# An encoder block on eight cores: input weights stored in load blocks, a two-part modulation, and q, k and v for two token groups in turn

## The edit

The host stores w_ada, the q, k, v, gate and Fourier weights and w_na in the order in which they are loaded, so that a partition's piece is 4 KB (w_ada) or more in memory instead of 1 or 2 KB. Shift and scale are computed and applied for channels 0 to 511 when w_ada's blocks 0 and 2 are there, and then for the other half. x tiles 4 to 7 wait for the second half of the q weights (before: for the last block of w_ada), and k and v weights wait for tile 7. The order of projections is now q of groups 0 and 1, k of both, v of both, then group 2 with the fold, then group 3.

```diff
@@ phase_a_steps
-    groups = [["q0", "q1", "q2", "k0", "q3", "k1", "v0", "k2", "v1", "k3", "v2", "v3"],
-              [kind + str(idx) for kind, idx in fold], [kind + str(idx) for kind, idx in qkv], last]
-    order = [(g, name) for g, names in enumerate(groups) for name in names]
+    order = [(g, kind + str(idx)) for kind in "qkv" for g in range(2) for idx in range(4)]
+    order += [(2, kind + str(idx)) for kind, idx in fold] + [(3, name) for name in last]
...
     for q, t in due:
-        put(ahead(t - 8.5), "S", 2 * q)
-        put(ahead(t - 7.5), "S", 2 * q + 1)
-        put(ahead(t - 6.5), "L", q)
-        put(ahead(t - 5.5), "D", q)
+        if q < 4:
+            put(4, "S", 2 * q)
+            put(4, "S", 2 * q + 1)
+            put(4, "L", q)
+            put(4, "D", q)
+            put(4, "B", q, 0)
+            put(4, "B", q, 1)
+            continue
+        e = 2 * q + 7
+        put(max(e, ahead(t - 8.5)), "S", 2 * q)
+        put(max(e + 1, ahead(t - 7.5)), "S", 2 * q + 1)
+        put(max(e + 2, ahead(t - 6.5)), "L", q)
+        put(max(e + 3, ahead(t - 5.5)), "D", q)
         if q <= 8:
-            put(ahead(t - 2.6), "B", q, 0)
-            put(ahead(t), "B", q, 1)
+            put(max(e + 4, ahead(t - 2.6)), "B", q, 0)
+            put(max(e + 6, ahead(t)), "B", q, 1)
@@ pe_program
-            for nb in range(4):
+            for nb in (0, 2, 1, 3):
                 e.wait_ge(s_wa[nb], 16)
...
-            ins.then_inc(s_mod)
+                ins.then_inc(s_mod)
...
+                            if p == 0 and kc >= 4:
+                                e.wait_ge(s_h0, kc - 3)
+                                e.wait_ge(s_h1, kc - 3)
@@ act_program
-            e.wait_ge(s_m1, 1)
-            for q in range(2):
-                for kc in range(4, 8):
-                    ins = e.activation(out=hT_own[:, kc, q * 256:(q + 1) * 256],
...
+            e.wait_ge(s_tp, 4)
+            e.wait_ge(s_m1, 2)
+            for kc in range(4, 8):
+                e.activation(out=hT_own[:, kc, 256:512], in_=bank_bf(3)[:, (kc - 4) * 256:(kc - 3) * 256], func=AF.Identity,
+                             scale=gs1[:, kc:kc + 1], bias=sh1[:, kc:kc + 1]).then_inc(s_h1)
@@ dve_program
+            for half in range(2):
+                h4, g4 = slice(4 * half, 4 * half + 4), slice(8 + 4 * half, 12 + 4 * half)
+                e.wait_ge(s_mod, 2 * half + 2)
...
+                for q in range(1 if half else 2):
+                    e.wait_ge(s_tp, 2 * q + half + 1)
+                    for kc in range(4 * half, 4 * half + 4):
+                        ins = e.tensor_scalar(out=hT_own[:, kc, q * 256:(q + 1) * 256],
...
@@ pool_program
-            for nb in range(4):
-                e.dma_start(out=wada_buf[nb], in_=wada_v[:, :, nb * 512:(nb + 1) * 512]).then_inc(s_wa[nb], 16)
+            for nb in (0, 2, 1, 3):
+                e.dma_start(out=quarters(wada_buf[nb]), in_=wada_d[nb].rearrange("c p n -> p c n")).then_inc(s_wa[nb], 16)
             for i in range(2):
-                e.dma_start(out=Wqkv[0][:, :, 256 * i:256 * i + 256],
-                            in_=win_v[:, :, 256 * i:256 * i + 256]).then_inc(s_win["qr"[i]], 16)
-            for i, kind in ((1, "k"), (2, "v")):
-                for hf in range(2):
-                    ks = slice(4 * hf, 4 * hf + 4)
-                    e.dma_start(out=Wqkv[i][:, ks, :], in_=win_v[:, ks, i * 512:(i + 1) * 512]).then_inc(s_win[kind], 16)
+                e.dma_start(out=flat(Wq[i]), in_=wq_d[i]).then_inc(s_win["qr"[i]], 16)
+            e.wait_ge(s_x[3], 32)
+            for i in range(2):
+                e.dma_start(out=flat(Wk[i]), in_=wk_d[i]).then_inc(s_win["kl"[i]], 16)
+            for hf in range(2):
+                e.dma_start(out=flat(Wv[:, 4 * hf:4 * hf + 4, :]),
+                            in_=wv_d[:, 2048 * hf:2048 * hf + 2048]).then_inc(s_win["v"], 16)
...
-                    if p == 4:
-                        e.wait_ge(s_pj, 4)
+                    if p == 12:
+                        e.wait_ge(s_xs, 8)
@@ sp_program
                 if n == 4:
-                    e.wait_ge(s_wa[3], 16)
+                    e.wait_ge(s_win["r"], 16)
```

More of the change, by code:

```diff
@@ L130, in build_program @@
     cst_d = din("cst", [128, 896], BF16)
-    wada_d = din("w_ada", [1024, 6144])
+    wada_d = din("w_ada", [12, 4, 128, 1024])
     bada_d = din("b_ada", [1, 6144])
-    win_d = din("w_in", [1024, 4096])
-    wuT_d = din("wu_t", [512, 1024])
+    wq_d = din("w_q", [2, 128, 2048])
+    wk_d = din("w_k", [2, 128, 2048])
+    wv_d = din("w_v", [128, 4096])
+    wg_d = din("w_g", [8, 128, 2048])
+    wuT_d = din("wu_t", [128, 4096])
     btab_d = din("btab", [128, 8 * BT_HEAD])
@@ L137, in build_program @@
     twb_d = din("twb", [1, 128], BF16)
-    wna_d = din("w_na", [512, 1024])
+    wna_d = din("w_na", [128, 4096])
     wfna_d = din("wfn_a", [512, 1024])
@@ L219, in V, with flat, quarters @@
             return v
+        def flat(tile):
+            return tile.rearrange("p a b -> p (a b)")
+        def quarters(tile):
+            return tile.rearrange("p (c a) b -> p c (a b)", c=4)
         def bank(k):
@@ L255, in build_program @@
         screp = V(12 * KB, [128, 8, 128], BF16)
-        wada_buf = [V((14 + i * 8) * KB, [128, 8, 512], BF16) for i in range(4)]
+        wada_buf = [V(o * KB, [128, 8, 512], BF16) for o in (14, 46, 22, 54)]
         hT_own = V(14 * KB, [128, 8, 2048], BF16)
@@ L265, in build_program @@
         btab_h = V(105 * KB, [128, 8, BT_HEAD], BF16)
-        Wqkv = [V((131 + i * 8) * KB, [128, 8, 512], BF16) for i in range(3)]
+        Wq = [V((131 + i * 4) * KB, [128, 8, 256], BF16) for i in range(2)]
+        Wk = [V((139 + i * 4) * KB, [128, 8, 256], BF16) for i in range(2)]
+        Wv = V(147 * KB, [128, 8, 512], BF16)
         xs = [V((155 + i * 2) * KB, [128, 1024], BF16) for i in range(4)]
@@ L321, in build_program @@
         s_mod, s_m1, s_vk, s_ak = sem("mod1_mm"), sem("mod1_ready"), sem("dve_own"), sem("act_own")
-        s_win = {k: sem(f"w{k}_in") for k in "qrkvw"}
+        s_win = {k: sem(f"w{k}_in") for k in "qrklvw"}
         s_ss, s_lnx = sem("x_ss"), sem("x_ln")
         s_x, s_rst, s_xs = [sem(f"x_in{i}") for i in range(4)], sem("x_rstd"), sem("xs_ready")
-        s_tp, s_tpe, s_tpa = sem("tp_done"), sem("hT_ready"), sem("hT_ready_act")
+        s_tp, s_tpe, (s_h0, s_h1) = sem("tp_done"), sem("hT_ready"), [sem("hT0_upper"), sem("hT1_upper")]
         s_pj, s_pe_ev = sem("proj_done"), sem("proj_out")
@@ L415, in pe_program @@
                     if kind in "qkvw" and p == FIRST[kind]:
[L416 to L419, removed]
+                        e.wait_ge(s_win[kind], 16 if kind in "qk" else 32)
+                    if o == 0 and idx == 2 and kind in "qk":
+                        e.wait_ge(s_win["r" if kind == "q" else "l"], 16)
+                    out = bank(1 + (p + 3) % 6)
                     hts = hT_own[:, :, o * 512:(o + 1) * 512] if o < 4 else hTh
@@ L422, in pe_program @@
                     if kind in "qk":
+                        W = (Wq if kind == "q" else Wk)[idx // 2][:, :, idx % 2 * 128:idx % 2 * 128 + 128]
                         for kc in range(8):
-                            ins = e.matmul(out[:, 0:n], lhsT=Wqkv["qk".index(kind)][:, kc, idx * 128:(idx + 1) * 128],
+                            if p == 0 and kc >= 4:
+                                e.wait_ge(s_h0, kc - 3)
+                                e.wait_ge(s_h1, kc - 3)
+                            ins = e.matmul(out[:, 0:n], lhsT=W[:, kc, :],
                                            rhs=hts[:, kc, 0:n], start=(kc == 0), stop=(kc == 7))
@@ L427, in pe_program @@
                         for kc in range(8):
-                            ins = e.matmul(out, lhsT=hts[:, kc, idx * 128:(idx + 1) * 128], rhs=Wqkv[2][:, kc, :],
+                            ins = e.matmul(out, lhsT=hts[:, kc, idx * 128:(idx + 1) * 128], rhs=Wv[:, kc, :],
                                            start=(kc == 0), stop=(kc == 7))
@@ L715, in act_program @@
                         e.wait_ge(s_bn, j - 2)
-                    e.activation(out=sq[j % 3][:, 0:n], in_=bank(1 + p % 6)[:, 0:n], func=AF.Square,
+                    e.activation(out=sq[j % 3][:, 0:n], in_=bank(1 + (p + 3) % 6)[:, 0:n], func=AF.Square,
                                  bias=bin_pp[:, bcol:bcol + 1], scale=1.0)._wait_ge(s_pj, p + 1).then_inc(s_sq)
@@ L829, in dve_program @@
             scale_x(1)
[L830 to L834, removed]
+            for half in range(2):
+                h4, g4 = slice(4 * half, 4 * half + 4), slice(8 + 4 * half, 12 + 4 * half)
+                e.wait_ge(s_mod, 2 * half + 2)
+                e.tensor_tensor(out=ppx[:, h4], in0=bank(7 - half)[:, h4], in1=bada_pp[:, h4], op=ALU.add).then_inc(s_vk)
+                e.tensor_tensor(out=ppx[:, g4], in0=bank(7 - half)[:, g4], in1=bada_pp[:, g4], op=ALU.add).then_inc(s_vk)
+                own += 2
```

(55 more changed lines are left out.)

13 lines of the change are left out of this document (2 added, 11 removed).

## What the kernel has to compute

```python
mod = silu(c) @ w_ada + b_ada          # shift1, scale1, gate1, shift2, scale2, gate2
h = rmsnorm(x, norm1_w) * (1 + scale1) + shift1
q, k, v, u, g_a, g_b = split(h @ w_in + b_in)   # 512, 512, 512, 512, 1024, 1024 columns
q, k = rmsnorm_per_head(q), rmsnorm_per_head(k)
y_na = neighbourhood_attention(q, k, v, rpb) @ w_na_out
y_fn = real(fft2(u)) @ w_fn_out + b_fn_out
x = x + gate1 * ((sigmoid(g_a) * y_na + sigmoid(g_b) * y_fn) @ w_o)
h2 = rmsnorm(x, norm2_w) * (1 + scale2) + shift2
x = x + gate2 * (square(relu(h2 @ w_mlp_in)) @ w_mlp_out)
```

## The kernel as it stood

| | |
|---|---|
| time before, median of 3 runs | 1049.33 us (1048.73 to 1050.73) |
| the profiled execution's own time | 1052.26 us |
| its span, slowest core | 1050.6 us (cores 1040.3 to 1050.6) |
| TensorE matmul busy | 951.3 us (91%) |
| VectorE, ScalarE, GpSimd busy | 473.4, 398.5, 213.4 us |
| DMA queue of GpSimd (converting) | 31856 packets, 32.25 MB, 22.0% of 16 engines |
| DMA queue of SyncE | 29408 packets, 70.56 MB, 20.6% |
| PE busy in tenths, 40 slices of 26 us | 1249998888888789999999999999999999999998 |

### Profiler output for the unedited kernel

How to read it: one execution, slowest core, us unless ns; L and a number is a source line. 1 busy time by engine, 2 the same in 40 slices (tenths; PEclk the granted TensorE clock), 3 DMA queues, 4 the chain that set the end, 5 groups by cost and what they waited for, 6 DMA issues and landing times.

```text
span 1050.6 us, 15911 instructions; the slowest of 8 cores (1040.3 to 1050.6 us)
## 1 busy us (share of the span) xinstructions
PE 951.3 (91%) x5930; PEld 480.6 (46%) x6032; DVE 473.4 (45%) x854; ACT 398.5 (38%) x648; POOL 213.4 (20%) x166
## 2 busy tenths in 40 slices
PE   1249998888888789999999999999999999999998
PEld 1114444565555644444444544444444444444443
DVE  1117756666666832222235653334433433344333
ACT  3147887766656822222246741111111111111110
POOL 3004225000100023433324371011501060000000
PEclk9969999999998999999999999999999999999999
DMA  9975926777686591100139681040404030000113
GB/s 181 171 140 113 187 92 161 132 138 175 88 159 187 152 140 41 41 21 21 41 106 228 226 190 52 0 80 21 141 1 80 1 121 1 1 1 21 80 61 160
DMA packets 61339, 103.82 MB, mean 99 GB/s; under 512 B 4304, under 2 KB 40272, under 8 KB 61264
## 3 DMA queue, kind: packets, MB, share of 16 engines
q0 software_dynamic: 31856, 32.25, 22.0%
q1 hardware_dynamic: 29408, 70.56, 20.6%
HBM read 122.45 MB, written 12.58 MB: 129 GB/s over the span
## 4 chain that ended last, share of the span: by engine, by line
PE 79%; DMA 8%; ACT 4%; DVE 4%; issue 3%; POOL 1%; another core or an unknown queue 1%; SPq 0%; DVEq 0%; ACTq 0%; POOLq 0%
PE ps_all L646 21%; PE ps_all L662 21%; PE ps_all L550 11%; PE ps_all L424 4%; PE ps_all L506 4%; DMA arena<-x 4%; DMA arena<-w_ada 3%; PE ps_all L596 3%; PE ps_all L593 3%; PE ps_all L428 3%; PE ps_all L624 3%; ACT arena L736 2%; PE ps_all L461 2%; PE ps_all L570 1%; DVE arena L948 1%
## 5 line engine op out<-in xcount | busy, mean ns | idle before, releaser
L646 PE MATMUL ps_all<-arena 128*128 128x512 bf16 x1004 | 222.4, 379 | 1.1
L662 PE MATMUL ps_all<-arena 128*128 128x512 bf16 x1002 | 222.1, 379 | 1.2
L800 ACT ACTIVATE arena<-ps_all 128x512 f32<-128x512 f32 x128 | 76.3, 597 | 336.3 <-PE ps_all L646 334.6
L662 PEld LDWEIGHTS ps_all<-arena 128*128 128x128 bf16 x1024 | 100.3, 98 | 120.7
L646 PEld LDWEIGHTS ps_all<-arena 128*128 128x128 bf16 x1024 | 100.0, 98 | 120.4
L1034 DVE SCALAR_TENSOR_TENSOR arena<-ps_all,arena 128x512 bf16<-128x512 f32 x128 | 88.5, 692 | 138.9 <-ACT arena L800 138.9
L1050 DVE TENSOR_TENSOR arena<-ps_all,arena 128x512 f32<-128x512 f32 x128 | 88.5, 692 | 122.4 <-PE ps_all L662 122.4
L550 PE MATMUL ps_all<-arena 128*128 128x512 bf16 x500 | 115.3, 380 | 0.6
L1134 POOL TENSOR_TENSOR arena<-arena 128x1024 bf16<-128x1024 f32 x32 | 75.4, 2364 | 114.5 <-PE ps_all L662 73.4
L736 ACT ACTIVATE arena<-ps_all 128x1280 bf16<-128x1280 f32 (+1 forms) x64 | 77.5, 1211 | 39.3 <-PE ps_all L461 38.6
L424 PE MATMUL ps_all<-arena 128*128 128x512 bf16 (+1 forms) x284 | 69.0, 387 | 20.3 <-DMA arena<-w_in 18.2
(11 more groups left out here) (110 smaller groups left out, 988.6 us busy)
## 6 DMA issues: line engine op xcount, KB each, us to landing
arena<-x SPq DMA_DIRECT2D x50, 512.0 KB, 7.9
arena<-w SPq DMA_DIRECT2D x32, 512.0 KB, 3.8
arena<-w_ada POOLq DMA_DIRECT2D x12, 1024.0 KB, 13.3
arena<-w POOLq DMA_DIRECT2D x32, 256.0 KB, 8.0
out<-arena SPq DMA_DIRECT2D x16, 512.0 KB, 2.7
arena<-w_in POOLq DMA_DIRECT2D x14, 512.0 KB, 24.2
scr_rows<-arena SPq DMA_DIRECT2D x32, 128.0 KB, 3.5
arena<-scr_rows SPq DMA_DIRECT2D x16, 256.0 KB, 3.1
```

Source lines behind the costliest of these rows:

```text
L646: ins = e.matmul(bank(n % 4), lhsT=W1q[qt % 2][:, kc, fc * 128:(fc + 1) * 128], rhs=h2T[:, kc, tb * 512:(tb + 1) * 512], start=(kc == 0), ...
L662: ins = e.matmul(bank(4 + n % 4), lhsT=aTq[i % 2][:, fc, tl * 128:(tl + 1) * 128], rhs=W2q[qt % 2][:, fc, hc], start=(fc == 0), stop=(fc = ...
L800: e.activation(out=sqf[n % 2], in_=bank(n % 4), func=AF.Square).then_inc(s_sqf)
```

## A guess before measuring

Input transfers were taken to bound the first 80 us, with TensorE mostly waiting: 19.5 us from 9.5 earlier projections, less 2 us for transposes and modulation and some for ScalarE, leaves about 16; forecast 1033 us, range 1025 to 1041.

## Measured

Change in run time: +0.55%.

The changed kernel takes 1055.08 us (median of 5 runs, 1054.17 to 1055.93), the kernel before 1049.33 us (1048.73 to 1051.05) on the same chip. The ratio is 1.0055, with a 95% interval of 1.0043 to 1.0066: slower by about 5.8 us. The forecast was 1033 us. Some executions of every kernel are slower because the cores of one die get a lower clock; the ratios here leave these out, the medians do not.

What follows compares the result with a forecast made beforehand.

Steps and rivals of the forecast that it cites:

- gain of 16 us: Whole kernel: about 16 us left after the 2 us taken back and some going into ScalarE's operations.
- The modulation weights land at 36 us, the q weights at 42, tile 7 at 49.5: Input loads at the start: estimated landings, from 39.95 us for modulation and 46.43 for the first q weights before.
- the forecast of 29 to 26 us: Modulation weight load: its cost falls from about 29 to 26 us of all DMA engines.
- The first four q blocks end near 52 us: First q projections on TensorE: start at about 40.5 us instead of 46.4, four done near 52.
- TensorE waits about 2 us for the second group's transposes, and four more q end at 62: After the first four q: a wait of about 2 us, four more q until 62, then k weights already landed.
- At 71.4 us 12.5 projections are done: TensorE at 71.4 us: about 12.5 projections done instead of 3.
- The gain of 19.5 us: The 9.5 additional projections done by 71.4 us, at about 2.05 us each with their sums.
- ScalarE's three operations for each q and k block take a little back: Sixteen q and k blocks in a row: some of the saving goes into ScalarE, leaving about 16 us.
- From 71 us on TensorE is nearly continuous, so what is saved reaches the end: After 71.4 us: TensorE nearly continuous, so time saved earlier should reach the kernel's end.
- The strongest way to the other side: x of the third group delays the k weights: Shared DMA engines: k weights late, TensorE waits near 75 us at lowered clock, 1053 us; chance of slower 0.03.

## Looking back

### Why the prediction was wrong

The main cause of the slower time is the new order of work, with the places that it gives to the preparation of later tokens (square sums, root, scaling, transposes). With the order and these places put back, and everything else as changed, the kernel took 1043.72 us, 0.9945 (0.9924 to 0.9966) of the kernel before; with them it took 1.0055 (1.0043 to 1.0066). They cost 11.5 us, more than the rest of the change gains.

Half of that comes from one detail. The change adds earliest places (2q + 7) to its steps. They move the square sums of x tiles 8 to 11, the third group of 512 tokens, from steps 9, 10, 14 and 15 to steps 15 to 18, at the end of sixteen q and k blocks. TensorE then reaches the transposes of this group before their input is scaled, ahead of v projections that were ready. It waits 4.4 us for the first of them and goes on at a lowered clock (0.83 in 100 to 120 us). With those earliest places alone taken away the kernel took 1047.64 us, 1.0001 (0.9980 to 1.0022) of the kernel before, and the granted clock in that stretch was 1.00. So this detail alone decides between slower and even. It does not explain the whole distance to the forecast.

Why there was no gain of 16 us is a sum of its own, in ratios to the kernel before:

- **Layout, queue order and modulation in halves** alone, with order and holds as before: 0.9897, 1038.28 us, a gain of 10.8 us. The first k projection started at 58.3 us instead of 70.4 (core 0). This half of the mechanism was right in kind, though its landings were forecast too early; which of the three parts gives how much was not tried.
- **The holds** (x tiles 4 to 7 behind the q weights, k and v weights behind tile 7) raise it to 0.9945, 5.0 us. The DMA engines stood idle for 5.5 us of 40 to 60 us, between the landing that ends a hold and the first bytes of what was held.
- **The new order**, with its steps from the old formula, raises it to 1.0001, 5.9 us.
- **The earliest places** raise it to 1.0055, 5.7 us.

Each of the last three is uncertain by about 3 us. The split also depends on the order in which the parts are added: in the new order, letting x tiles 4 to 7 go earlier changed nothing (1055.13 us).

Point by point:

- *The modulation weights land at 36 us, the q weights at 42, tile 7 at 49.5.* All came later. In the converting queue a megabyte cost 0.94 x 35 x 16 / 4.42 = 119 engine-us before and 0.867 x 34 x 16 / 4.44 = 106 after (2171 packets, 86.7% of 5 to 39 us). These 11% are close to the forecast of 29 to 26 us. But the queue moved only 4.29 MB before and 4.44 after in the same 34 us (core 2), and more than the four modulation blocks' 4.2 MB was through by 39 us, so that the q weights must have shared the engines with the last block. That block was there 0.3 to 1.5 us earlier than before on the same core (cores 0, 2 and 4; 39.8 us on core 4), where the forecast had 4. q started at 43.2 us, forecast 40.5. Tile 7 was there at 56.0 us: the q weights came later than forecast, and then the first hold emptied the engines for 2.0 us, for which the forecast, a sum of full engines, had no term. The second hold emptied them for 3.5 us behind tile 7. The Trainium skill, "DMA: Bandwidth & Descriptors", section "Specifications", puts the least transfer for line rate at 512 bytes. The modulation weights' pieces were above that before, and the trace agrees in so far as doubling their packets (1 to 2 KB written) took the cost of one from 0.114 to 0.217 us, nearly twice.
- *The first four q blocks end near 52 us.* 53.5 us, right within the shift above.
- *TensorE waits about 2 us for the second group's transposes, and four more q end at 62.* This is the step that failed first, by size: it waited 18.4 us (53.5 to 71.9), and four more q ended near 81.8. The forecast took the landing of x for its readiness. Between them lay square sums on ScalarE (the first at 55.2 us, behind the q norms), two scalings of 1.4 us, four groups of transposes of 1.0 us at the lower clock, and four evictions of 1.37 us, all through one PSUM bank and one VectorE: 12 us from the first transpose (59.96) to the first q (71.93). With three banks for them and both scalings ahead, the first q of the group started 4 us earlier on core 0, and the kernel took 1052.47 us. Taking this stall away by projecting group 0's q, k and v first brought nothing by itself: TensorE then waited for the k weights until 62.0 us (core 0), the stall near 105 us stayed, and the kernel took 1056.79 us.
- *At 71.4 us 12.5 projections are done.* Four were, against three before. The gain of 19.5 us hung on this count; some 3 us of it existed.
- *ScalarE's three operations for each q and k block take a little back.* The forecast left 1.5 us for this (17.5 less 16), without a source. Each block needs 0.69 + 0.68 + 0.63 = 2.0 us of ScalarE (L731, L739 and L741 of the changed kernel) against 1.94 us from one projection start to the next on TensorE. Four square sums of just over 1 us each had to fit in as well at the end of the run. So ScalarE ended the last k block at 105.2 us, 8 us after TensorE had ended its matmuls (97.3, core 4). Before that it had stood idle for 14.6 us while TensorE waited for the second group (59 to 74 us, core 0), and the x tiles of the third group had landed by 80 us, when the DMA engines fell idle; the order of steps kept their sums back to the end of the run. Leaving out most of the four sums (3.0 us of work) brought the kernel to 1050.19 us, 4.7 us less. With the sums earlier ScalarE was just as full (19.69 of 20 us, 80 to 100 us), but TensorE met only short waits of up to 0.75 us.
- *From 71 us on TensorE is nearly continuous, so what is saved reaches the end.* False for the new order: from 100 to 120 us TensorE was busy 13.6 us on core 0 where it had been busy 18.5 before. The forecast had read the continuity off the old order. Mixing q, k and v again in each group, but leaving the fold of the Fourier weights and the third group's steps where the change has them, still took 1053.60 us, so it is not the run of q and k blocks alone that breaks it.
- *The strongest way to the other side: x of the third group delays the k weights.* It did not happen: no k projection of the changed kernel waited for its weights on any core, and the time was lost to preparation on ScalarE and VectorE. That this rival's 1053 us lie near the measured 1055 is luck.

What stays open: the 5.9 us of the new order with its steps from the old formula are not split between the first stall, the full ScalarE and the fold's place. No run moved the fold alone, and none joined several of the changes tried, such as three banks together with the earlier sums.

### What to carry to other kernels

When the order of work changes, place each in-order preparation anew: reckon with the time from the landing of an input to its last eviction on each engine (16 us here, from tile 7 at 56.0 to the first q at 71.9), not with the landing. Moving only the transposes behind projections that were ready gained 3.1 us; moving the whole preparation earlier, square sums first, gained 5.7. Count the engine that normalises in a run of like blocks: where it needs 2.0 us a block and TensorE 1.94, anything else it has to do comes out late, and should go well ahead of the point where TensorE needs it. Hold a transfer behind another only if the DMA engines stay fed in between; each hold here left them empty for 2 to 3.5 us.

### What the runs showed of the hardware

- A hold by semaphore between two queues left the DMA engines empty for 2.0 us (GpSimd's queue landing, SyncE issuing) and for 3.5 us (the other way round). The two together are more than the larger packets saved on the four modulation blocks, (119 - 106) x 4 / 16 = 3.3 us.
- A stall costs more than its wait, as the clock falls with it. After the wait of 4.4 us the granted clock was 0.50 for 3.6 us (core 4), and sixteen matmuls took 5.90 us instead of 3.62. After the first stall, eight took 3.57 us instead of 1.89. The Trainium skill, "TensorE: Matmul & The Clock Gate", section "What's actually happening", gives 1.2 and 2.4 GHz as the two levels, and the two durations, with a ratio of 1.9, fit them.
- An engine that is full need not cost much: with ScalarE busy 19.69 of 20 us and the third group's sums in between, TensorE was busy 18.44 of the same 20 us and 19.03 of the next.
- Cores with the same program can be several us apart after the first 170 us. In the kernel with the old order and the holds, attention starts between 172.4 and 178.7 us; without the holds between 170.0 and 172.0, all cores within 2 us.
